# Two transformer blocks on one core: the router's steps reordered, the last expert given back by halves, and the norm between the blocks folded into columns and row factors

**Profile.** The page is one execution under the profiler, slowest core; times in us unless marked ns, Lnnn a source line. Parts: engine busy times, 40 slices in busy tenths (PEclk is TensorE's granted clock), DMA queues, the critical chain, the costliest instruction groups (busy, mean ns, idle before and its releaser), DMA issues.

```text
span 2444.1 us, 34902 instructions
## 1 busy us (share of the span) xinstructions
PE 2310.9 (95%) x10627; PEld 1894.0 (77%) x10627; DVE 1706.2 (70%) x2214; ACT 1412.8 (58%) x2063; POOL 42.2 (2%) x69
## 2 busy tenths in 40 slices
PE   6999999897999999999999799988999999879998
PEld 5777887676788888888888678877888788668887
DVE  4777877665899998998999755466554555654554
ACT  4545444444777777778777654456544544575443
POOL 1000111000000000000000000000000000000000
PEclk8999999998999999999999989999999999889999
DMA  8755886643899999999999945543556465321661
GB/s 296 274 168 178 303 297 240 235 150 91 291 367 353 348 367 354 357 359 352 367 352 367 314 138 183 193 157 111 174 185 192 158 195 180 124 73 61 207 189 52
DMA packets 411195, 571.46 MB, mean 234 GB/s; under 512 B 28103, under 2 KB 324465, under 8 KB 410962
## 3 DMA queue, kind: packets, MB, share of 16 engines
q1 hardware_dynamic: 401200, 543.13, 66.8%
q0 software_dynamic: 6960, 23.79, 3.1%
q10 hardware_dynamic: 2930, 3.22, 0.4%
HBM read 568.98 MB, written 1.05 MB: 233 GB/s over the span
## 4 chain that ended last, share of the span: by engine, by line
PE 85%; DVE 7%; ACT 5%; issue 2%; DMA 1%; SPq 1%; ACTq 0%; DVEq 0%
PE bank L344 75%; DVE lo L323 2%; PE bank L537 1%; PE bank L2499 1%; ACT xn L102 1%; ACT hi L321 1%; PE bank L2606 1%; SPq L270 1%; DVE xn L102 1%; PE bank L772 1%; DVE x_res L102 1%; ACT L102 1%; DVE small L102 1%; DMA router_sb<-router_w 1%; ACT aT_hi L102 1%
## 5 line engine op out<-in xcount | busy, mean ns | idle before, releaser
L323 DVE TENSOR_TENSOR lo<-raw,hi 128x1024 fp32r<-128x1024 f32 x997 | 1178.0, 1221 | 191.1 <-ACT hi L321 176.5
L321 ACT ACTIVATE hi<-raw 128x1024 fp32r<-128x1024 f32 x997 | 1004.5, 1054 | 121.5 <-PE bank L344 110.1
L344 PE MATMUL bank<-hi,aT_hi 128*128 128x512 f32 (+1 forms) x2016 | 816.5, 405 | 28.2 <-ACT proj L102 11.6
L344 PE MATMUL bank<-hi,aT_lo 128*128 128x512 f32 (+1 forms) x2016 | 793.0, 393 | 0.0
L344 PE MATMUL bank<-lo,aT_hi 128*128 128x512 f32 (+1 forms) x2016 | 792.3, 393 | 0.0
L344 PEld LDWEIGHTS bank<-hi,aT_hi 128*128 128x128 f32 x2016 | 385.0, 191 | 110.0 <-issue 17.7
L344 PEld LDWEIGHTS bank<-hi,aT_lo 128*128 128x128 f32 x2016 | 384.4, 191 | 82.5 <-issue 0.4
L344 PEld LDWEIGHTS bank<-lo,aT_hi 128*128 128x128 f32 x2016 | 385.9, 191 | 75.0 <-issue 1.7
L344 PE MATMUL bank<-hi,hidT_hi 128*128 128x512 f32 x792 | 310.6, 392 | 6.6 <-DVE hidT_lo L547 5.7
L344 PE MATMUL bank<-lo,hidT_hi 128*128 128x512 f32 x792 | 309.3, 391 | 0.0
L344 PE MATMUL bank<-hi,hidT_lo 128*128 128x512 f32 x792 | 309.3, 390 | 0.0
(11 more groups left out here) (305 smaller groups left out, 1605.0 us busy)
## 6 DMA issues: line engine op xcount, KB each, us to landing
raw<-moe_w_gate SPq DMA_DIRECT2D x352, 256.0 KB
raw<-moe_w_up SPq DMA_DIRECT2D x352, 256.0 KB
raw<-moe_w_down SPq DMA_DIRECT2D x176, 512.0 KB
raw<-ffn_w_gu SPq DMA_DIRECT2D x352, 256.0 KB
raw<-ffn_w_down SPq DMA_DIRECT2D x110, 512.0 KB
raw<-ada_w SPq DMA_DIRECT2D x56, 512.0 KB
raw<-w_in SPq DMA_DIRECT2D x56, 512.0 KB
ada_slot<-ada_w POOLq DMA_DIRECT2D x40, 512.0 KB, 6.0
```

Of the source, the lines that this page charges most:

```text
L321: act.activation(hi[u % SPL][:, :], raw[r % RAW][:, :], ACTF.Copy).then_inc(hi_done, 1)
L323: dve.tensor_tensor(lo[u % SPL][:, :], raw[r % RAW][:, :], hi[u % SPL][:, :].bitcast(F32), ALU.subtract).then_inc(lo_done, 1)
L344: ins = pe.matmul(bank, left[a], right[b], start=first and n == 0, stop=last and n == 2)
```

**Old kernel.**

| what | before |
|---|---|
| time, median of 3 runs | 2445.71 us (2440.72 to 2449.26) |
| profiled execution, its time | 2445.38 us |
| its span | 2444.1 us |
| TensorE (PE) busy | 2310.9 us, 95% |
| VectorE (DVE) busy | 1706.2 us, 70% |
| ScalarE (ACT) busy | 1412.8 us, 58% |
| mean granted TensorE clock | 0.967 |
| chain that ended last | PE 85%, DVE 7%, ACT 5%, issue 2%, DMA 1% |

**Reference program.**

```python
def first_block(x, ...):
    for l in range(2):
        ...
        x = x + g1[:, None] * hybrid_mixer(h, w_in[l], w_out[l], att_out_g[l], ret_out_g[l])
        h = rms_norm(x, norm_ffn_g[l]) * (1.0 + sc2[:, None]) + sh2[:, None]
        f = swiglu(h, ...) if l == 0 else moe_ffn(h, router_w[0], moe_w_gate[0], moe_w_up[0], moe_w_down[0])
        x = x + g2[:, None] * f
    return rms_norm(x, final_norm_g)

def moe_ffn(h, w_router, w_gate, w_up, w_down):      # n = 256 tokens, 8 experts, D_FF 2816
    logits = xf @ w_router
    top_logits, top_idx = lax.top_k(logits, 2)
    top_w = jax.nn.softmax(top_logits, axis=-1)
    ...                                              # each expert's swiglu on the tokens that chose it
    y = jax.ops.segment_sum(yb * w_buf[:, None], tok_buf, num_segments=n + 1)[:n]

def second_block(x, ...):                            # x is first_block's result
    for l in range(2):
        x = x + 0.5 * swiglu_2(rmsnorm(x, ffn1_norm[l]), ffn1_w_gu[l], ffn1_w_down[l])
        proj = rmsnorm(x, norm[l]) @ w_in[l]         # l = 0: gMLP and differential attention
        ...                                          # l = 1: MLA and grouped-query attention
        x = x + mix
        x = x + 0.5 * swiglu_2(rmsnorm(x, ffn2_norm[l]), ffn2_w_gu[l], ffn2_w_down[l])
```

**Change tried.** The change has four parts.

1. The route. The second half of the mixer's output for tile 1 is added before more weights are split (`ahead` is 0 in layer 1), both late steps come earlier, the scores are summed by halves, the high and low parts of tile 1 are made between its scores and its choice, and TensorE reads the branch register as soon as the busiest count is known. The fold of the router's gain and bias moves from slots 6 to slots 10 and 11 of the mixer.
2. The experts' end. Expert 6 is given back in steps 1 and 2 of expert 7, and gated and added to x in steps 3 and 4. The last expert's down product is made half by half, and each half of its result is given back into a bank of its own, gated and added to x straight from that bank.
3. The final norm. x is turned before its row factors are known. The gain of the final norm is multiplied into the gain columns of the next norm once, early; x itself is normed later, in `second`, and the product of the two norms' row factors goes to `r_keep`.
4. The second block. Row sums, square roots, lambdas, the gain column and some turns are emitted at other slots, and `slab_by_unit` waits for each bank just ahead of its first product.

```diff
     def slab_by_unit(...):
-        PE.need(*marks, *(m for b in banks for m in bank_mark[b]))
+        PE.need(*marks)
...
             for t in range(NT):
+                if j == 0:
+                    PE.need(*bank_mark[banks[t]])
...
     def out_second(...):
         st["use"] += 4
-        split_to(u + 7)
+        split_to(u + 4 + ahead)
...
+    def fold_final():
+        PE.need(final_in[0], *bank_mark[7])
+        m = PE.did(pe.transpose(psum[7][:, 0:KD], final_rows[:, :], ident[0:KD, 0:KD]))
+        at = col_at["ffn1_norm_2"]
+        m = DVE.run([m], dve.tensor_tensor, final_cols[:, :], psum[7][:, 0:KD], cols[:, at:at + KD], ALU.mult)
...
     def hybrid_mixer(layer): # slot(n)
-            if n == 6 and layer:
+            if n == 10 and layer:
                 fold_router()
+            if n == 11 and layer:
+                fold_bias()
...
+            if n == 11 and layer:
+                fold_final()
...
-        out_second([a[:, 4:8, :] for a in aT], chain["T"], between, 0, inside)
+        out_second([a[:, 4:8, :] for a in aT], chain["T"], between, 0, inside, 0 if layer else 3)
...
     def route_tokens(): # rest()
-            run_late(1)
-            turn(1, 0)
-            score(0)
-            split(0)
-            run_late()
-            turn(1, 1)
-            best(0)
-            rstd(1)
-            score(1)
-            split_hi = split
-            b = best(1)
-            eq4, w4, out, n = choose([b])
-            split_hi(1)
-            first_pair()
-            busy = DVE.run([n], dve.tensor_copy, busiest_i[:, :], busiest[:, :])
+            score(0, 0)
+            score(0, 1)
+            run_late(1)
+            turn(1, 0)
+            run_late(1)
+            turn(1, 1)
+            score(1, 0)
+            split(0)
+            rstd(1)
+            best(0)
+            score(1, 1)
+            split(1)
+            b = best(1)
+            split_to(st["use"] + 1)
+            eq4, w4, out, busy = choose([b])
+            PE.need(busy)
+            pe.reg_load(most[mybir.EngineType.PE], busiest_i[0:1, 0:1])
+            first_pair()
             route["weights"] = weights(eq4, w4, out)
...
-        most = nc.values_load(busiest_i[0:1, 0:1], engines=compute, min_val=0, max_val=S)
-        with nc.If(most > SLOTS):
+        with nc.If_cmp(most, SLOTS, "IS_GT"):
...
-        def finish(t):
-            a = DVE.run(gates_mark, dve.tensor_tensor, xn[:, t, :], ysum[:, t, :], gates[:, 1, :], ALU.mult)
-            set_x(t, DVE.run([a, x_mark[t]], dve.tensor_tensor, x[:, t, :], x[:, t, :], xn[:, t, :], ALU.add))
-            r, m = rstd_tile(t)
-            set_x(t, DVE.run([m, fm], dve.scalar_tensor_tensor, out=x[:, t, :], in0=x[:, t, :],
-                             scalar=r, in1=final_g[:, :], op0=ALU.mult, op1=ALU.mult))
-        finish(0)
-        late.append(lambda: finish(1))
+        def add_y(t, half):
+            b = 4 + 2 * t + half
+            bank_mark[b] = gated_add(t, half, psum[b][:, :], (moe_y, 2 * t + half + 1), 1, tmp=ysum)
+        add_y(0, 0)
+        add_y(0, 1)
+        late.append(lambda: add_y(1, 0))
+        late.append(lambda: add_y(1, 1))
+
+    def normed_final():
+        fm = fetch("final_g_in", (), (final_g[:, :], io["final_norm_g"]...))
+        r, ss, v = {}, tiny(NT), tiny(NT)
+        def turn(t, half):    # transposes of x[:, t] into banks 2 to 5 (t = 0) or 6 and 7 (t = 1), behind half_mark
...
+        def scaled(t, turned):
+            a = DVE.run([r[t][1], fm, turned], dve.scalar_tensor_tensor, out=x[:, t, :], in0=x[:, t, :], scalar=r[t][0],
+                        in1=final_g[:, :], op0=ALU.mult, op1=ALU.mult)
+            set_x(t, a)
+            return square_sum(t, ss)
+        gain = lambda k: final_cols[:, k:k + 1]
+        groups = turn(0, 0) + turn(0, 1)
+        marks = [plain_tile(0, groups[0:2], gain), None]
+        run_late(1)
+        marks[0] += plain_tile(0, groups[2:4], gain)
+        run_late()
+        split_to(st["use"] + 4)
+        def second():
+            groups = turn(1, 0) + turn(1, 1)
+            done = plain_tile(1, groups, gain)
+            for t in range(NT):
+                r[t] = rstd_tile(t)
+            scaled(0, marks[0][-1])
+            sq = scaled(1, groups[-1][2])
+            a = ACT.run([sq], act.activation, v, ss, ACTF.Sqrt, bias=eps_col[:, :], scale=1.0 / D)
+            a = DVE.run([a], dve.reciprocal, v, v)
+            for t in range(NT):
+                turned["r"] = DVE.run([a], dve.tensor_tensor, r_keep[:, t:t + 1], v[:, t:t + 1], r[t][0], ALU.mult)
+            return done
...
     def experts_on_slots():
+        def down_by_half(g):  # both weight units for half 0 into bank 4, then both for half 1 into bank 5
...
-        def give_back(p, t):
+        def give_back(p, t, of=(0, 1)):    # of: which experts of the pair
...
+        def fold(t):
+            a = V.run([*added[NE // 2 - 1], *gates_mark], dve.tensor_tensor, ysum[:, t, :], ysum[:, t, :], gates[:, 1, :], ALU.mult)
+            folded[t] = V.run([a], dve.tensor_tensor, x[:, t, :], x[:, t, :], ysum[:, t, :], ALU.add)
+
+        def give_last(t, half):
+            bank, at = psum[4 + 2 * t + half], slice(S + t * P, S + (t + 1) * P)
+            part = slice(half * SLAB, (half + 1) * SLAB)
+            B.need(*halves[NE - 1, half], *kept[NE // 2 - 1], *bank_67[0])
+            pe.matmul(bank[:, :], onehotT[:, at], y_split[1][0][:, part], start=True, stop=False)
+            pe.matmul(bank[:, :], onehotT[:, at], y_split[1][1][:, part], start=False, stop=True).then_inc(moe_y, 1)
...                             # in expert 7: give_back(3, t, (0,)) in steps 1 and 2, fold(0) and fold(1) in steps 3 and 4
-        weigh(NE - 1, down(g - 1, 0, last=True))
+        weigh(NE - 1, down_by_half(g - 1))
         for t in range(NT):
-            give_back(NE // 2 - 1, t)
-        V.need(*added[NE // 2 - 1])
+            for half in range(2):
+                give_last(t, half)
+        V.need(folded[1])
...
-    ffn_2("ffn1", 0)
+    ffn_2("ffn1", 0, normed_final())
```

More of the change, by code:

```diff
@@ L909, in normed_plain, with gated_add @@
         return turned
-    def gated_add(t, half, bank, mark, gate=None, factor=1.0):
+    def gated_add(t, half, bank, mark, gate=None, factor=1.0, tmp=None):
         xs = x[:, t, half * SLAB:(half + 1) * SLAB]
@@ L917, in gated_add @@
         else:
-            tmp = xn[:, t, half * SLAB:(half + 1) * SLAB]
+            tmp = (tmp or xn)[:, t, half * SLAB:(half + 1) * SLAB]
             a = DVE.run([mark, *gates_mark], dve.tensor_tensor, tmp, bank,
@@ L1305, in fold_router, with fold_bias @@
         b = DVE.run([b], dve.reduce_sum, rows_of_b, prod.rearrange("p (k e) -> p e k", k=KD), axis=AX.X)
+        route.update(folded=[a], rows_of_b=(rows_of_b, b))
+    def fold_bias():
+        rows_of_b, b = route["rows_of_b"]
         PE.need(b, *bank_mark[7])
@@ L1309, in fold_router @@
         bank_mark[7] = (m,)
-        route["folded"] = [a, m]
+        route["folded"].append(m)
     def hybrid_mixer(layer):
@@ L1547, in even_mixer @@
         ws_in = fetch("w_s_in", x_mark[0:1], (w_s[:, :, :], io["ev_w_s_2"][0].rearrange("g i j -> i g j")))
-        m, chain, rotated, lam_mark = {}, {}, {}, []
+        m, chain, rotated = {}, {}, {}
         free = table("decay")
@@ L1574, in rope_tables, with squares, summed @@
             return views, marks
-        def sums(c, at, marks):
[L1579 to L1583, removed]
+        def squares(c, at, marks):
+            return [ACT.run([m[c, t], *marks], act.activation, xn[:, t, at:at + SLAB], proj[:, t, c * SLAB:(c + 1) * SLAB],
+                            ACTF.Square) for t in range(NT)]
+        def summed(at, marks):
+            ss = tiny(NT * 8)
+            return ss, DVE.run(marks, dve.reduce_sum, ss.rearrange("p (t n) -> p t n", t=NT),
+                               xn[:, :, at:at + SLAB].rearrange("p t (n d) -> p t n d", n=8), axis=AX.X)
+        def sums(c, at, marks):
+            return summed(at, squares(c, at, marks))
         def rotate(c, tabs, marks):
@@ L1613, in lambdas, with lambda_exps, lambda_cut @@
                             row(f"ev_lam_k{i + 1}_2"), ALU.mult)
-            a = DVE.run([a], dve.reduce_sum, lam, pr.rearrange("p (i d) -> p i d", i=2), axis=AX.X)
-            a = ACT.run([a], act.activation, lam, lam, ACTF.Exp)
+            chain["lam"] = lam, DVE.run([a], dve.reduce_sum, lam, pr.rearrange("p (i d) -> p i d", i=2), axis=AX.X)
+        def lambda_exps():
+            lam, a = chain["lam"]
+            chain["lam"] = lam, ACT.run([a], act.activation, lam, lam, ACTF.Exp)
+        def lambda_cut():
+            lam, a = chain["lam"]
             a = DVE.run([a], dve.tensor_tensor, lam[:, 0:1], lam[:, 1:2], lam[:, 0:1], ALU.subtract)
-            lam_mark.append(DVE.run([a], dve.tensor_scalar, lam[:, 0:1], lam[:, 0:1], lam_init, None, ALU.subtract))
-            return lam[:, 0:1]
```

(115 more changed lines are left out.)

48 lines of the change are left out of this document (33 added, 15 removed).

**Effect.** The kernel now needs 1.4% less time.

The kernel after the change took 2409.94 us, the median of four runs (2402.52 to 2412.53), against 2443.22 us for the kernel before on the same chip (four runs, 2439.11 to 2449.26). The ratio is 0.9862, with a 95% interval of 0.9841 to 0.9883. The profiled execution took 2412.53 us.

What follows compares the result with a forecast made beforehand. The prediction took TensorE (95% busy) to bound the kernel, with time to be won only where it idles. 15 + 9 + 6 + 4 - 1.5 = 32.5 us off 2445.7 gave 2413 us, range 2402 to 2428 us.

Steps and rivals of the forecast that it cites:

- The end of the experts: From the last expert's down products to the next unbroken products: x turned sooner, both tiles alike, moved norming hidden; 15 us won.
- The loss in the last expert: Adding expert 6 early puts some 8 us of VectorE work in a nearly full expert; 1.5 us lost.
- The route: Choice of experts: both tiles' scores end some 6 us earlier, early register read saves about 3 us; 9 us in all.
- The router's fold: In the mixer, where TensorE waited 7.4 us: a later fold should find VectorE done; 6 us won.
- The rival: Last expert starved of low parts, norming in `second` stalls the next step: 32 us eaten plus 8, 2454 us; slower: chance 0.01.
- The second block: Reorderings in the second block act on many waits of 2 to 3 us each; 4 us won.

**Why the prediction was right: TensorE's idle time at two seams, with two terms given back.**

The kernel got 33 us faster (2443.22 to 2409.94 us, ratio 0.9862). The main cause is that TensorE stands idle for far less time at the two ends of the experts. Between the last expert's down products and the second step of the next FFN 49.8 us became 33.6, and between the layer's mixer and the first expert's second step 60.0 became 49.0. In the first of these TensorE's idle time fell by 9.9 us (16.0 to 6.1), in the second by 5.7 us (16.8 to 11.2); most of the rest is the same products at a higher granted clock. Over the whole kernel the idle time fell by 24.0 us and the busy time by 8.9 us, with the same number of products to within one. A fetch that no longer stops VectorE inside the mixer gave 5.9 us more. With the orders of the route and of the router's fold put back and all else kept, the kernel took 2422.63 us beside 2441.31 us before (ratio 0.9918 against 0.9862, 14 us of the 33). The forecast was 2413 us, from the sum 15 + 9 + 6 + 4 - 1.5.

- **The end of the experts, forecast 15 us, measured 16.3 us.** The claim that tile 0 could be turned 15 us sooner held: its transposes start 6.1 us behind the start of the last down products and not 21.3. The claim that both tiles move alike was wrong: tile 1 is turned after 10.7 us and not 30.9, 20 us sooner. The claim that norming x and working out the row factors would be hidden behind tile 1's products was also wrong: TensorE then waits 3.9 us for low parts of weights, because ScalarE works through four half sums and two whole ones of squares before it splits again. The two misses nearly cancel, so that the term came out so close is in part luck. In a kernel that leaves the norm of x and its row factors out (and the gating in the last expert, which lies earlier), the wait is gone and the stretch is 5.6 us shorter, 1.7 us of it because 24 products then ran at the full clock.
- **Which half of it carries it.** With the norm put back in front of the turn the stretch was 3.6 us longer (2412.79 us in all), 0.9 us of it a wait for the transfer of the final gain; the fold itself is worth 2.4 to 2.7 us, an estimate from 3.3 to 3.6 us (the change's stretch took 33.6 and 33.9 us in two kernels, this one 37.2) less the 0.9. With the last pair given back whole it was 13.6 us longer, of which the last expert gave 4.0 back (2413.01 us in all). By the traces the halves win more than the fold of the norm. By the times alone neither of these two steps can be told from nothing.
- **The clock goes with the idle time.** The stretch's mean granted clock was 0.79 before and is 0.95 after. With the last pair given back whole, the 12 products behind the first turn took 0.42 us each, and 0.23 us after the change. Of the 16.3 us 4.5 are products that run faster, and of the route's 11.0 us 5.3 (granted clock 0.74 before, 0.86 after). The sum had no term for this. The Trainium skill, TensorE: Matmul & The Clock Gate, "What's actually happening", describes a gate that passes half or all of the pulses of a 2.4 GHz clock depending on how busy TensorE was; the two durations fit 1.2 and 2.4 GHz.
- **The loss in the last expert, forecast 1.5 us, measured 4.1 us.** The term was mis-sized. It counted only VectorE's extra work, but eight products of 0.23 us (1.8 us) were moved into a stretch where TensorE has no gap. VectorE's work cost 2.4 us: with the gating of the sum of experts 0 to 6 left out, TensorE's wait for `hid`, the gated values that it turns next, fell from 2.8 to 0.9 us. With the last pair given back whole, the experts took the 760.3 us of before.
- **The route, forecast 9 us, measured 11.0 us.** The claim was that the scores of both tiles end 6 us earlier and that the branch overlaps the gathered rows for 3 us. The scores ended 9.2 us earlier (20.4 us behind the start of the last output products, 29.6 before), but the choice of experts began only 5.8 us earlier, as it waits for the row factor and the low parts of tile 1. Reading the register behind the experts' weights cost 5.5 us again, where the forecast had 3 us for the branch; that run also waited for the weights, so 5.5 is an upper bound. With all these orders put back together, but the scores still summed by halves, 8.3 of the 11.0 us came back. The earlier adds and the order of scores and parts were not undone by themselves, so their share is argued and not shown.
- **The router's fold, forecast 6 us, measured 5.9 us, for another reason.** The claim was that VectorE would be done in a later slot, and so that in the old one it was still at work. The size came out right by luck. In the kernel before VectorE itself sat idle there for 4.5 us, until the router's weights landed 13.8 us after their issue. With those weights fetched one stage earlier and the fold left in its old slot (one run), the mixer took 129.8 us, inside the 127.1 to 131.0 of the kernels with the new slot; with the old fetch it took 135.4 us.
- **The rival.** The fear was that the last expert would starve and the FFN would stall for 40 us together. Both things happened, at 2.4 us and 3.9 us. A second rival, that the stream of weights takes the earlier start back, falls: the experts' stretch was 764.1 us with the late start and 764.3 us with the early one.
- **The second block, forecast 4 us, measured 3.8 us.** The first mixer gave 4.9 us (its waits for `probs_d` fell from 5.1 to 2.5 us and those for `proj` from 5.2 to 1.9 us; the two are attention weights and input projections), and in all the other kernels with the new orders this stretch is as short, 450.1 to 452.4 us where it was 455.9. The second mixer gave 0.3 us. The last 24 output products took 1.4 us longer, 7.11 us for 5.75, which is not the change: the other kernels with the same instructions took 5.7 to 8.6 us for them. So 3.8 us is 5.2 us less what the clock took back at the end. These orders were not undone alone, and the second mixer's share stays open: its length moves by 7 us between executions of the same code.

**What to carry to other kernels.**

At a seam between stages, look first for what stands between the last product and the next turn and does not need to: a sum of squares, a gain, a read of a register, a small fetch. A row factor can be applied behind the products and a column gain can be folded once, but the work that is moved lands on engines that must prepare the next weights, so count it there. When an engine waits for another one, follow the second engine's own wait as well; here it led to a 32 KB transfer, and in one run an earlier issue did as well as a new slot. Work moved into a stretch where TensorE has no gap costs its full duration.

**What the runs showed of the hardware that was not expected.**

**A small transfer that takes six times as long.** The 32 KB of the router's weights landed 2.2 us after their issue at 220 us and 13.8 us after it at 441 us. The first is the kernel that fetches them one stage earlier, the second the kernel before. Traffic from 218 to 223 us in the first, and from 440 to 455 us in the second (the last two numbers are the DMA share and GB/s):

```profile
218.00:223.00 5.00, 3.81 (x10) 2.55 (x8) 2.67 (x8) 3.58 (x11) 0.00 (x0) 0.66 0.23 52
```

```profile
440.00:455.00 15.00, 7.91 (x35) 6.20 (x34) 9.56 (x14) 4.49 (x5) 0.00 (x0) 0.83 1.02 347
```

In the second the small transfer was issued behind two larger ones on its own queue, beside the weights of another queue. The Trainium skill, DMA: Bandwidth & Descriptors, "Queues, rings and completion order", says that each engine takes turns between the queues that have work, a whole packet at a time; the two landings agree with that, though no run here separates the queues: whether the stream of weights or the two transfers ahead of it held the small one up stays open.

**A branch is dear when nothing covers it.** In the kernel before, TensorE reads the register at 610.6 us, and its next product starts at 614.66 us, 4.1 us later. The trace shows nothing else that TensorE waited for in between:

```profile
L2356 PEldq TENSOR_LOAD <-busiest_i x1: 483/483/483, 610.6 to 610.6; - x1
```

In the kernel that reads it behind the experts' weights 4.7 us passed, but there the trace names VectorE's low parts as what came last.

**The same code at another clock.** Seven of the kernels profiled have the same instructions from the last round of the second block's third FFN to that of its last FFN. Four took 329 us for it, one 333.2 us, and two, the kernel after the change among them, 336.0 and 336.4 us. One part of it, the heads of the second mixer, in the kernel after and in the one that fetches the router's weights earlier (length, busy times, and behind them the granted clock):

```profile
2146.00:2200.00 54.00, 45.52 (x252) 38.94 (x251) 25.90 (x50) 31.19 (x71) 0.00 (x0) 0.81 0.13 40
```

```profile
2148.00:2196.00 48.00, 38.06 (x246) 32.46 (x246) 25.71 (x50) 30.21 (x69) 0.00 (x0) 0.96 0.11 34
```

The instructions are the same, the granted clock is 0.81 in one and 0.96 in the other. The difference of 7 us is as large as the smaller steps of this change, and could be most of the 10 us between the shortest and the longest run of the kernel after, which was not shown. The kernel before took 336.2 us there, so before and after are compared in traces of the same kind.
